# Rolling the expert-tile loops: unrolled steps under nested branches become register loops on four engines

## The chip, the cores and the metric

The kernel runs on one core of one Trainium2 chip. The metric is the device time in microseconds (us); the figure for the kernel before is the median of 3 runs. All other times come from one profiled execution. Engines: PE is TensorE (PEld its weight loads), DVE is VectorE, ACT is ScalarE, POOL is GpSimd, SP is SyncE, which issues nearly all DMAs. A "q" behind a name (PEldq, SPq) means an instruction of that engine's sequencer: a register operation, a branch, a wait or a DMA issue.

## The reference

One layer of a decoder trunk for 272 prompt tokens (256 and 16 meta tokens) and 32 sample tokens. The first part (a combined input projection, a convolution branch, a gated-delta branch) is not touched. The change lies in the mixture of experts that follows:

```python
def moe(xn, w_router, b_router, w_up, b_up, w_down, b_down):
    logits = (xf @ w_router + b_router).astype(f32)      # 32 experts
    top_v, top_i = lax.top_k(logits, TOP_K)              # 4 of 32 for each token
    gates = jax.nn.softmax(top_v, axis=-1)
    ...                                                  # rows grouped by expert
    def expert_block(args):
        xblk, e = args
        hmid = xblk @ w_up[e] + b_up[e]                  # 1024 -> 2048
        hg = jnp.minimum(hmid[:, :D_FF], SWIGLU_LIMIT)
        hl = jnp.clip(hmid[:, D_FF:], -SWIGLU_LIMIT, SWIGLU_LIMIT)
        act = hg * jax.nn.sigmoid(SWIGLU_ALPHA * hg) * (hl + 1.0)
        return act @ w_down[e] + b_down[e]               # 1024 -> 1024
```

Everything is float32. An expert's weights are 8 MB (up) and 4 MB (down).

## The kernel before

The 288 tokens that leave the layer (`T - META`) make 1152 pairs of token and expert. They are sorted by expert and cut into tiles of `SL = 32` slots; each of the `NE = 32` experts has at least one tile, and `nx` more tiles are needed for the experts with more than 32 pairs. `nx` is computed on the chip and lies in `info_i[0]`; it is at most `XB = 35`. In this execution 51 tiles run (3264 matmuls of L1242, 64 to a tile), so `nx` is 19. Tiles are numbered `b` = 0 to 50 and always run in that order.

**Weights.** The sync engine (L462) loads the experts in turn: `wup[k]` (1 MB, L437) and `wdn[k]` (0.5 MB, L440) for k = 0 to 7. There is one buffer for each k. A load for the next expert waits until the last tile of this expert has used that chunk (`up_used`, `down_used`); which tile that is, it reads from `info_i`.

**A tile step on PE** (`tile_step`, L1290): two register loads that say how many landings to wait for (`landed_for`, L1263), the bias (`up_bias`, L1228), the first half of the up product (L1242), the turn of the previous tile's activations (L1219), the gather of the next tile's rows (L1210), the previous tile's down product (L1254), the second half of the up product (L1242), the turn of the gathered rows (L1219), and the previous tile's addition into the output (`combine`, L1276 and L1280, in the trace 16 and 8 pairs of weight load and matmul). DVE, ACT and POOL have tile steps of their own that wait on PE's semaphores and prepare masks, activations and copies.

**Control flow.** On each of the four engines tile 1 and what is before it are written out. Then tiles 2 to 27 (`FIXED = 28`) are unrolled by a Python loop with constant `b`. Tiles 28 to 62 are unrolled too, each in an `If(nx > b - FIXED)` that is nested in the one before, so that the first that fails jumps to the end of all of them. Three tiles with `b = nx + 28` to `nx + 30` in a register and a last written-out tile follow. With `nx` = 19 the If at tile 47 fails and the code of 16 tile steps is jumped over. The kernel has register loops (`Fori`) elsewhere, for instance on PE at L765 and L789 (two passes each; a pass is one of the 8 rounds of the input projection, L737), on DVE at L1822.

`Fori(a, b)` emits a register that is set, one pass of the body, an addition, and a compare-and-branch back to the body's start.

Of the kernel before, what the change touches and what calls it, by code (L numbers as in the profile page):

```python
# [35 lines left out]
NE = 32  # L36
# [3 lines left out]
W = D // G  # L40
XB = ((T - META) * TOPK - NE) // SL
NT = NE + XB
NMORE = -(-(T - META) // SL) - 1
LAST = 4
FIXED = NE - LAST
N_INFO = 1 + NT + NE
HALF = 512
V_ROUND = 2
EPS = 1e-6
# [61 lines left out]
def build(nc, a):  # L111
    ctx = ExitStack()
    with ctx:
# [23 lines left out]
        temps = sb("temps", [P, 5 * 1024])  # L137
# [3 lines left out]
        def small(n, dt=F32):  # L141
            v = misc[:, off[0]:off[0] + n]
            off[0] += n
            return v if dt == F32 else v.bitcast(dt)
# [14 lines left out]
        ekd = small(8)  # L159
        iota_t = small(max(NT + 4, SL))  # L160
        iota_e = iota_t[:, 0:NE]
        info_i = small(N_INFO, I32)
        brt = small(32)
        mx8 = small(24).rearrange("p (c n) -> p c n", c=3)
        ix8 = small(24, U32).rearrange("p (c n) -> p c n", c=3)
# [105 lines left out]
        off0 = temps[:, 2336:2339].unsqueeze(2)  # L271
        cmp = temps[:, 3072:3072 + NE * NMORE].rearrange("p (e m) -> p e m", m=NMORE)
        ixf = temps[:, 2400:2424].rearrange("p (c n) -> p c n", c=3)
        info = temps[0:1, 2464:2464 + N_INFO]
        tcmp = zs[:, :, :].rearrange("p k n -> p (k n)")[:, 0:(NT + 1) * NE].rearrange("p (t e) -> p t e", e=NE)
        etab = temps[:, 2160:2160 + NT + 1]

# [201 lines left out]
        def _(pool):  # L479
# [168 lines left out]
            def selected(b):  # L648

                if not first(b):  # L650
                    pool.wait_ge(s["bias_used"], b)
                gt_(sel[0:NE * G], qsel[0:NE * G], selcol[0:NE * G, bass.ds(b, 1)].to_broadcast((NE * G, P)), ALU.mult  # L652
                    ).then_inc(s["sel_ready"], 1)

            def choose(b):

                pool.wait_ge(s["p_ready"], b)
                pool.wait_ge(s["match_ready"], b)
                gt_(psum2, peq[:, :, 0:2, :], peq[:, :, 2:4, :], ALU.add).then_inc(s["match_used"], 1)  # L659
                pool.wait_ge(s["match_used"], b)  # L660
                pool.wait_ge(s["gathered"], b)
                gt_(pmat, psum2[:, :, 0, :], psum2[:, :, 1, :], ALU.add).then_inc(s["p_ready"], 1)
# [3 lines left out]
            choose(1)  # L666
            pool.wait_ge(s["tab_ready"], 1)
            selected(1)
            for b in range(2, FIXED):
                choose(b)  # L670
                selected(b)
            nx = pool.value_load(info_i[0:1, 0:1], min_val=0, max_val=XB)
            with ExitStack() as more:
                for b in range(FIXED, FIXED + XB):
                    more.enter_context(pool.If(nx > b - FIXED))
                    choose(b)
                    selected(b)
            for i in range(LAST - 1):
                b = nx + (FIXED + i)
                choose(b)  # L680
                selected(b)
            choose(nx + (NE - 1))
            selected(nx + (NE - 1))

# [2 lines left out]
        def _(pe):  # L687
# [602 lines left out]
            def tile_step(b):  # L1290
                prev = b - 1
                now_in, prev_in = landed_for(b), landed_for(prev)
                up_bias(b)
                up(b, range(0, 4), now_in)
                turn_act(prev)
                gather(b + 1)
                down(prev, range(KC), prev_in)
                up(b, range(4, KC), now_in)
                turn_xg(b + 1)
                combine(prev)  # L1300
# [58 lines left out]
            spread_choice()  # L1359
            start_h()  # L1360
            combine(0)
            for b in range(2, FIXED):
                tile_step(b)
            nx = pe.value_load(info_i[0:1, 0:1], min_val=0, max_val=XB)
            with ExitStack() as more:
                for b in range(FIXED, FIXED + XB):
                    more.enter_context(pe.If(nx > b - FIXED))
                    tile_step(b)
            for i in range(LAST - 1):
                b = nx + (FIXED + i)  # L1370
                tile_step(b)
            b, prev = nx + (NE - 1), nx + (NE - 2)
            now_in, prev_in = landed_for(b), landed_for(prev)
            up_bias(b)
# [23 lines left out]
        def _(act):  # L1398
# [325 lines left out]
            sigmoid(0)  # L1724
            tile_step(1)
            copy_choice()
            for b in range(2, FIXED):
                tile_step(b)
            nx = act.value_load(info_i[0:1, 0:1], min_val=0, max_val=XB)
            with ExitStack() as more:  # L1730
                for b in range(FIXED, FIXED + XB):
                    more.enter_context(act.If(nx > b - FIXED))
                    tile_step(b)
            for i in range(LAST - 1):
                b = nx + (FIXED + i)
                tile_step(b)
            copy_actt(nx + (NE - 2))
            sigmoid(nx + (NE - 1))
            copy_actt(nx + (NE - 1))
# [18 lines left out]
        def _(dve):  # L1758
# [3 lines left out]
            def then(ins):  # L1762

                n[0] += 1
                ins.then_inc(s["dve_chain"], 1)
                dve.wait_ge(s["dve_chain"], n[0])
# [545 lines left out]
            then(v.tensor_reduce(etab.unsqueeze(2), tcmp, AX.X, ALU.add))  # L2312
            then(v.tensor_scalar(etab, etab, float(NE - 1), None, ALU.min))
            v.tensor_scalar(selcol[:, 1:NT + 1], etab[:, 1:NT + 1], ecol, None, ALU.is_equal)
            then(v.tensor_scalar(info[:, 1:1 + NT], etab[0:1, 0:NT], 16.0, 16.0, ALU.mult, ALU.add))
            v.tensor_copy(info_i[0:1, 1:1 + NT], info[:, 1:1 + NT]).then_inc(s["tab_ready"], 1)

# [21 lines left out]
            def take_y(b):  # L2339
                dve.wait_ge(s["down_used"], b * KC + KC)  # L2340
                v.tensor_copy(ysb, y_bank).then_inc(s["y_ready"], 1)  # L2341
# [33 lines left out]
            place_choice(0)  # L2375
            choice(1)
            place_choice(1)
            for b in range(2, FIXED):
                tile_step(b)
            nx = dve.value_load(info_i[0:1, 0:1], min_val=0, max_val=XB)  # L2380
            with ExitStack() as more:
                for b in range(FIXED, FIXED + XB):
                    more.enter_context(dve.If(nx > b - FIXED))
                    tile_step(b)
            for i in range(LAST - 1):
                b = nx + (FIXED + i)
                tile_step(b)
            take_y(nx + (NE - 2))
            choice(nx + (NE - 1))
            activate(nx + (NE - 1), None)  # L2390
# [41 lines left out]
```

## Time and profile before

| | |
|---|---|
| median of 3 runs | 1554.18 us (1554.1 to 1557.44) |
| the profiled execution | 1554.18 us, its span 1552.4 us |
| PE busy | 1369.8 us (88%) |
| PE matmuls, weight loads | 12283, 12284 |
| DVE, ACT, POOL busy | 41%, 14%, 17% |
| DMA | 466.19 MB, mean 300 GB/s |
| granted TensorE clock, mean | 0.944 |

The span is the time from the first to the last instruction of the program; the run's own time is 1.8 us more. The tiles of the experts take the part from 553 us on. A group of the trace gives the busy time of instructions from one line, the mean of one, and the idle time ahead of them with what ended it. "issue" stands for idle time in which the engine waited for nothing that the profile shows.

### The profile page before, as it was taken

The numbers are of one execution on the slowest core, as the hardware profiler recorded it, in microseconds if no ns is written. First come the engines' busy times: TensorE is split into PE (matmuls) and PEld (weight loads), VectorE is DVE, ScalarE is ACT, GpSimd is POOL, SyncE is SP. The second block draws the span as 40 slices with busy tenths as digits, with TensorE's granted clock in tenths as the row PEclk, the third lists the DMA queues.
The fourth block names the chain that finished last, engine by engine and source line by source line (L and its number), as shares of the span: only waits on it lengthen the run. The fifth ranks groups of instructions, "written<-read, shape, count | busy, mean of one in ns | idle before, by whom it ended". The sixth has DMA issues, their size and how long they took to land.

```text
span 1552.4 us, 31165 instructions
## 1 busy us (share of the span) xinstructions
PE 1369.8 (88%) x12283; PEld 720.0 (46%) x12284; DVE 637.1 (41%) x1422; ACT 211.5 (14%) x560; POOL 269.0 (17%) x321
## 2 busy tenths in 40 slices
PE   7999999999898989769999997797797997977876
PEld 5778777778787434223333332332242332322322
DVE  2999755553572252214242422221232332221222
ACT  2111242414240111000000000000000000000001
POOL 2008700224220010102121211110111111110100
PEclk9999999999999999889999998998898999998997
DMA  8888678304027689999969999999999999999796
GB/s 189 123 174 133 103 117 129 114 9 110 1 103 251 254 356 416 417 414 399 404 282 368 401 415 411 416 416 412 413 409 407 410 400 414 411 412 414 307 410 267
DMA packets 136204, 466.19 MB, mean 300 GB/s; under 512 B 12334, under 2 KB 67254, under 8 KB 103271
## 3 DMA queue, kind: packets, MB, share of 16 engines
q1 hardware_dynamic: 135839, 463.37, 83.4%
q8 instruction: 99, 1.62, 0.4%
q0 software_dynamic: 48, 0.85, 0.2%
q14 instruction: 26, 0.21, 0.0%
q10 hardware_dynamic: 192, 0.13, 0.0%
HBM read 457.84 MB, written 7.34 MB: 300 GB/s over the span
## 4 chain that ended last, share of the span: by engine, by line
PE 63%; DMA 17%; DVE 5%; issue 5%; SPq 4%; POOL 3%; DVEq 1%; ACT 0%; POOLq 0%
PE psum L1242 18%; DMA arena<-in_w_up 16%; PE psum L1254 9%; PE psum L737 9%; PE psum L1210 5%; PE psum L1228 3%; PE psum L1276 3%; DVE acc L1814 3%; PE psum L1129 2%; PE psum L1219 2%; SPq L440 2%; PE psum L1137 2%; PE psum L820 2%; SPq L437 2%; POOL acc L535 2%
## 5 line engine op out<-in xcount | busy, mean ns | idle before, releaser
L1242 PE MATMUL psum<-arena,gate 128*32 128x512 f32 x3264 | 408.4, 631 | 124.5 <-DMA arena<-in_w_up 124.5
L2341 DVE COPY gate<-psum 128x256 f32<-128x256 f32 x51 | 21.7, 425 | 655.3 <-PE psum L1254 655.3
L1242 PEld LDWEIGHTS psum<-arena,gate 128*32 128x32 f32 x3264 | 97.9, 112 | 392.9 <-issue 285.4
L737 PE MATMUL psum<-arena 128*128 128x304 f32 (+1 forms) x1024 | 262.6, 419 | 3.4 <-DMA arena<-in_w_in 1.9
L737 PEld LDWEIGHTS psum<-arena 128*128 128x128 f32 x1024 | 196.5, 192 | 67.2 <-issue 2.4
L1254 PE MATMUL psum<-arena,gate 128*32 128x256 f32 x3264 | 189.5, 384 | 2.8 <-DMA arena<-in_w_down 1.8
L659 POOL TENSOR_TENSOR qkv<-qkv 128x192 f32<-128x192 f32 x50 | 80.8, 1616 | 632.6 <-DVE qkv L2303 632.6
L1254 PEld LDWEIGHTS psum<-arena,gate 128*32 128x32 f32 x3264 | 100.9, 110 | 87.2 <-issue 22.0
L1814 DVE SCALAR_TENSOR_TENSOR acc<-arena,pcol,acc x240 | 126.3, 608 | 0.0
L1210 PE MATMUL psum<-qkv 128*32 128x256 f32 (+1 forms) x1224 | 86.2, 396 | 0.7 <-DVE qkv L2266 0.7
L1697 ACT ACTIVATE gate<-psum 128x256 f32<-128x256 f32 x51 | 19.5, 383 | 477.9 <-PE psum L1219 477.9
L2347 DVE SCALAR_TENSOR_TENSOR qkv<-gate,qkv 128x1152 f32<-128x1152 f32 x51 | 72.1, 1414 | 4.7 <-ACT gate L1718 4.7
L1701 ACT ACTIVATE gate<-gate 128x256 f32<-128x256 f32 x51 | 21.2, 417 | 367.3 <-DVE gate L2328 367.3
L652 POOL TENSOR_TENSOR qkv<-qkv 128x128 f32<-128x128 f32 x51 | 20.6, 404 | 257.9 <-PE psum L1228 161.6
L1228 PE MATMUL psum<-qkv 128*128 128x512 f32 x102 | 59.0, 661 | 7.1 <-issue 6.8
L1219 PEld LDWEIGHTS psum<-ident,gate 128*128 128x128 f32 x204 | 21.0, 144 | 91.2 <-issue 89.6
L1276 PE MATMUL psum<-gate,qkv 32*128 32x256 f32 x800 | 57.3, 400 | 0.0
L2349 DVE TENSOR_TENSOR qkv<-qkv 128x576 f32<-128x576 f32 x51 | 51.7, 1013 | 1.8
L1210 PEld LDWEIGHTS psum<-qkv 128*32 128x32 f32 (+1 forms) x1224 | 30.0, 110 | 42.2 <-issue 33.7
L1219 PE MATMUL psum<-ident,gate 128*128 128x128 f32 x204 | 46.3, 310 | 0.7 <-ACT gate L1693 0.5
L1814 DVE SCALAR_TENSOR_TENSOR qkv<-arena,pcol,qkv 128x272 f32 (+3 forms) x144 | 42.4, 370 | 0.0
L1276 PEld LDWEIGHTS psum<-gate,qkv 32*128 32x128 f32 x800 | 36.1, 184 | 10.4 <-issue 9.3
(419 smaller groups left out, 1287.8 us busy)
## 6 DMA issues: line engine op xcount, KB each, us to landing
arena<-in_w_up SPq DMA_DIRECT2D x256, 1024.0 KB, 12.1
arena<-in_w_down SPq DMA_DIRECT2D x256, 512.0 KB, 8.6
arena<-in_w_in SPq DMA_DIRECT2D x32, 1024.0 KB, 10.5
arena<-in_w_conf_out SPq DMA_DIRECT2D x4, 1024.0 KB, 5.1
arena<-in_state_dn_S SPq DMA_DIRECT2D x8, 512.0 KB, 7.3
arena<-in_w_dn_out SPq DMA_DIRECT2D x1, 4096.0 KB, 14.3
out_ss<-arena SPq DMA_DIRECT2D x8, 512.0 KB, 6.2
arena<-in_w_out SPq DMA_DIRECT2D x1, 4096.0 KB, 17.1
```

Of the source, the lines that this page charges most:

```text
L437: sp.dma_start(wup[k], w_up_v[:, e, k, :]).then_inc(up_in[k], 16)
L659: gt_(psum2, peq[:, :, 0:2, :], peq[:, :, 2:4, :], ALU.add).then_inc(s["match_used"], 1)
L737: last = mm(bank[2 * (j % 2) + f][:, 0:cols.stop - cols.start], wring[:, slot, k, P * half:P * (half + 1)], rhs[:, k, cols], start=(k == 0 ...
L1210: last = mm(bank[0][SL * q:SL * (q + 1), 0:W], pmat[0:HROWS[c], c, :], xn2[0:HROWS[c], c, W * q:W * (q + 1)], start=(c == 0), stop=(c == 2 ...
L1219: last = nc.tensor.transpose(dst[:, P * i:P * (i + 1)], src[:, P * i:P * (i + 1)], ident[:])
L1228: last = mm(bank[2][:], sel[0:NE * G], flat, start=True, stop=False, skip_group_check=True)
L1242: last = mm(hidden(q)[v], xgT[:, i, SL * q0:SL * (q0 + 1)], parts(wup[k], q)[v], start=False, stop=(k == KC - 1), skip_group_check=True)
L1254: last = mm(y_bank[SL * q:SL * (q + 1), :], actT[:, i, SL * q0:SL * (q0 + 1)], wdn[k][:, W * q:W * (q + 1)], start=(k == 0), stop=(k == KC ...
L1276: last = mm(h_bank[q][:, W * c:W * (c + 1)], left[rows, n_cols(c)], right[rows, :], start=False, stop=True, skip_group_check=True)
L1814: last = stt(out, src(tap), weight(tap), out, ALU.mult, ALU.add)
L2347: stt(pgtmp, dest_row, slotcol[:, bass.ds(b, 1)], gate_row, ALU.is_equal, ALU.mult).then_inc(s["chosen"], 1)
L2349: v.tensor_tensor(pgtmp[:, 0:2 * N2], pgtmp[:, 0:2 * N2], pgtmp[:, 2 * N2:4 * N2], ALU.add).then_inc(s["chosen"], 1)
```

## The change

The unrolled tile steps become register loops on PE, ACT, DVE and POOL; SP is untouched.

- Tiles 2 to 15 run in `Fori(2, HEAD)` with `HEAD = 16`.
- Then `Fori(0, MID)` with `MID = 15`: each pass `i` loads its tile number from a new table in `info_i` (`O_MID + i`), runs one tile step, and then runs an inner `Fori(0, EXTRA)` with `EXTRA = 3`, whose body is one more tile step under `If(i + j * MID < nx)`.
- The last tile stays written out; `LAST` falls from 4 to 1.
- DVE builds the table in 11 small instructions on one partition, ahead of `tab_ready`. Entry `i` is `i` plus the number of extra tiles that passes before `i` have run.

The tiles, their order, and the work in each stay as they are. With `nx` = 19 passes 0 to 3 run three tiles each (16 to 27), passes 4 to 14 two each (28 to 49).

```diff
+HEAD = NE // 2
-LAST = 4
-FIXED = NE - LAST
+LAST = 1
+MID = NE - HEAD - LAST
+EXTRA = -(-XB // MID)
+O_MID = 1 + NT + NE
...
@@ PE (ACT and DVE alike; POOL with choose(b), selected(b) in place of tile_step(b))
-            for b in range(2, FIXED):
+            with pe.Fori(2, HEAD) as b:
                 tile_step(b)
             nx = pe.value_load(info_i[0:1, 0:1], min_val=0, max_val=XB)
-            with ExitStack() as more:
-                for b in range(FIXED, FIXED + XB):
-                    more.enter_context(pe.If(nx > b - FIXED))
-                    tile_step(b)
-            for i in range(LAST - 1):
-                b = nx + (FIXED + i)
+            with pe.Fori(0, MID) as i:
+                b = pe.value_load(info_i[0:1, bass.ds(i + O_MID, 1)], min_val=0, max_val=XB + MID - 1) + HEAD
                 tile_step(b)
+                with pe.Fori(0, EXTRA) as j:
+                    with pe.If(i + j * MID < nx):
+                        tile_step(b + j + 1)
...
@@ DVE, ahead of tab_ready
+            for j in range(EXTRA):
+                last = v.tensor_scalar(extra[:, :, j], iota_t[0:1, 0:MID], 0.0, None, ALU.mult)
+            then(last)
+            for j in range(EXTRA):
+                last = v.tensor_scalar(extra[:, :, j], extra[:, :, j], info[:, 0:1], -float(MID * j), ALU.add, ALU.add)
+            then(last)
+            then(v.tensor_scalar(extra, extra, 0.0, None, ALU.max))
+            then(v.tensor_tensor(extra, extra, iota_t[0:1, 0:MID].unsqueeze(2).to_broadcast((1, MID, EXTRA)), ALU.min))
+            then(v.tensor_reduce(info[:, O_MID:O_MID + MID].unsqueeze(2), extra, AX.X, ALU.add))
+            then(v.tensor_tensor(info[:, O_MID:O_MID + MID], info[:, O_MID:O_MID + MID], iota_t[0:1, 0:MID], ALU.add))
+            v.tensor_copy(info_i[0:1, O_MID:O_MID + MID], info[:, O_MID:O_MID + MID])
```

## Rows read from the trace of the kernel before

**Rows 1.** The page: PE's instruction queue, the chain by engine, two groups of PE.

```profile
q8 instruction: 99, 1.62, 0.4%
...
PE 63%; DMA 17%; DVE 5%; issue 5%; SPq 4%; POOL 3%; DVEq 1%; ACT 0%; POOLq 0%
...
L1242 PE MATMUL psum<-arena,gate 128*32 128x512 f32 x3264 | 408.4, 631 | 124.5 <-DMA arena<-in_w_up 124.5
...
L737 PE MATMUL psum<-arena 128*128 128x304 f32 (+1 forms) x1024 | 262.6, 419 | 3.4 <-DMA arena<-in_w_in 1.9
```

**Rows 2.** By stretch (us): length, PE, PEld, DVE, ACT, POOL busy; clock, DMA share, GB/s.

```profile
707.00:924.00 217.00, 217.00 (x2540) 84.86 (x2532) 79.39 (x154) 16.56 (x42) 39.11 (x41) 1.00 0.94 376
924.00:1100.00 176.00, 134.55 (x1461) 48.43 (x1464) 45.46 (x88) 9.47 (x24) 22.97 (x25) 0.90 1.01 414
1100.00:1431.00 331.00, 284.59 (x3105) 103.30 (x3108) 96.65 (x187) 20.11 (x51) 47.96 (x51) 0.92 1.01 410
...
1443.00:1463.00 20.00, 13.72 (x129) 4.84 (x132) 2.07 (x6) 1.18 (x3) 0.48 (x2) 0.83 0.59 233
```

**Rows 3.** PE in order of time, 1100 to 1431: start, length; 17 rows L1228.

```profile
1136.43 1.13 PE L1228 MATMUL psum<-qkv 128*128 128x512 f32 x2
...
1152.07 1.10 PE L1228 MATMUL psum<-qkv 128*128 128x512 f32 x2
...
1183.22 1.13 PE L1228 MATMUL psum<-qkv 128*128 128x512 f32 x2
...
1213.46 1.13 PE L1228 MATMUL psum<-qkv 128*128 128x512 f32 x2
...
1429.05 1.12 PE L1228 MATMUL psum<-qkv 128*128 128x512 f32 x2
```

**Rows 4.** PE's sequencer, 1134 to 1138 us: ns min/median/max, first and last start.

```profile
L1367 PEldq COMPARE_BRANCH  x1: 65/65/65, 1134.9 to 1134.9; - x1
...
L1263 PEldq TENSOR_LOAD <-misc x2: 294/296/297, 1135.0 to 1135.6; - x2
...
L1225 PEldq EVENT_SEMAPHORE  x1: 51/51/51, 1136.3 to 1136.3; - x1
```

**Rows 5.** The same steps at 795 to 799 and 1483 to 1487 us.

```profile
L1263 PEldq TENSOR_LOAD <-misc x2: 296/302/308, 796.7 to 797.3; - x2
...
L1225 PEldq EVENT_SEMAPHORE  x1: 51/51/51, 798.0 to 798.0; - x1
...
L1263 PEldq FUSED_REGOPS  x3: 51/151/151, 1483.9 to 1485.0; - x3
...
L1225 PEldq FUSED_REGOPS  x1: 47/47/47, 1485.3 to 1485.3; - x1
```

**Rows 6.** PE's sequencer in the whole span: the loop L765, the Ifs L1367.

```profile
L765 PEldq FUSED_REGOPS  x2: 50/50/50, 85.0 to 116.6; - x2
L765 PEldq ALU_OP  x2: 32/32/32, 116.2 to 147.2; - x2
L765 PEldq COMPARE_BRANCH  x2: 76/154/232, 116.3 to 147.3; - x2
...
L1367 PEldq COMPARE_BRANCH  x20: 65/65/6071, 1059.4 to 1443.1; - x20
```

**Rows 7.** DMA: 94 to 149 us (the only queue listed), then 1440 to 1460 us.

```profile
q1 hardware_dynamic: 8536, 8.61, 90.3%
...
q8 instruction: 4, 0.07, 1.3%
```

**Rows 8.** PE's weight loads in order of time across the failed If.

```profile
1450.98 0.50 PEld L1228 LDWEIGHTS psum<-qkv 128*128 128x128 f32 x2 [6.76 <-issue]
...
1469.81 0.30 PEld L1228 LDWEIGHTS psum<-qkv 128*128 128x128 f32 x2 [0.43 <-DVE gate L2334]
```

**Rows 9.** DVE in order of time, 548 to 562 us.

```profile
559.32 0.18 DVE L2315 TENSOR_SCALAR temps<-temps 1x67 f32<-1x67 f32 x1
```

**Rows 10.** PE in order of time, waits for weights in tile 1.

```profile
569.26 1.07 PE L1242 MATMUL psum<-arena,gate 128*32 128x512 f32 x8 [1.43 <-DMA arena<-in_w_up]
```

More of the change, by code:

```diff
@@ L42 @@
 NT = NE + XB
+HEAD = NE // 2
 NMORE = -(-(T - META) // SL) - 1
-LAST = 4
-FIXED = NE - LAST
-N_INFO = 1 + NT + NE
+LAST = 1
+MID = NE - HEAD - LAST
+EXTRA = -(-XB // MID)
+O_MID = 1 + NT + NE
 HALF = 512
@@ L161, in build @@
         iota_e = iota_t[:, 0:NE]
-        info_i = small(N_INFO, I32)
+        info_i = small(O_MID + MID, I32)
         brt = small(32)
@@ L273, in build @@
         ixf = temps[:, 2400:2424].rearrange("p (c n) -> p c n", c=3)
-        info = temps[0:1, 2464:2464 + N_INFO]
+        info = temps[0:1, 2464:2464 + O_MID + MID]
+        extra = temps[0:1, 2464 + O_MID + MID:2464 + O_MID + (1 + EXTRA) * MID].rearrange("p (i j) -> p i j", j=EXTRA)
         tcmp = zs[:, :, :].rearrange("p k n -> p (k n)")[:, 0:(NT + 1) * NE].rearrange("p (t e) -> p t e", e=NE)
@@ L668, in _ @@
             selected(1)
-            for b in range(2, FIXED):
+            with pool.Fori(2, HEAD) as b:
                 choose(b)
@@ L672, in _ @@
             nx = pool.value_load(info_i[0:1, 0:1], min_val=0, max_val=XB)
-            with ExitStack() as more:
-                for b in range(FIXED, FIXED + XB):
-                    more.enter_context(pool.If(nx > b - FIXED))
-                    choose(b)
-                    selected(b)
-            for i in range(LAST - 1):
-                b = nx + (FIXED + i)
+            with pool.Fori(0, MID) as i:
+                b = pool.value_load(info_i[0:1, bass.ds(i + O_MID, 1)], min_val=0, max_val=XB + MID - 1) + HEAD
                 choose(b)
                 selected(b)
+                with pool.Fori(0, EXTRA) as j:
+                    with pool.If(i + j * MID < nx):
+                        choose(b + j + 1)
+                        selected(b + j + 1)
             choose(nx + (NE - 1))
@@ L1361, in _ @@
             combine(0)
-            for b in range(2, FIXED):
+            with pe.Fori(2, HEAD) as b:
                 tile_step(b)
             nx = pe.value_load(info_i[0:1, 0:1], min_val=0, max_val=XB)
-            with ExitStack() as more:
-                for b in range(FIXED, FIXED + XB):
-                    more.enter_context(pe.If(nx > b - FIXED))
-                    tile_step(b)
-            for i in range(LAST - 1):
-                b = nx + (FIXED + i)
+            with pe.Fori(0, MID) as i:
+                b = pe.value_load(info_i[0:1, bass.ds(i + O_MID, 1)], min_val=0, max_val=XB + MID - 1) + HEAD
                 tile_step(b)
+                with pe.Fori(0, EXTRA) as j:
+                    with pe.If(i + j * MID < nx):
+                        tile_step(b + j + 1)
             b, prev = nx + (NE - 1), nx + (NE - 2)
@@ L1726, in _ @@
             copy_choice()
-            for b in range(2, FIXED):
+            with act.Fori(2, HEAD) as b:
                 tile_step(b)
             nx = act.value_load(info_i[0:1, 0:1], min_val=0, max_val=XB)
[L1730 to L1735, printed above, removed]
+            with act.Fori(0, MID) as i:
+                b = act.value_load(info_i[0:1, bass.ds(i + O_MID, 1)], min_val=0, max_val=XB + MID - 1) + HEAD
                 tile_step(b)
+                with act.Fori(0, EXTRA) as j:
+                    with act.If(i + j * MID < nx):
+                        tile_step(b + j + 1)
             copy_actt(nx + (NE - 2))
@@ L2377, in _ @@
             place_choice(1)
-            for b in range(2, FIXED):
+            with dve.Fori(2, HEAD) as b:
                 tile_step(b)
             nx = dve.value_load(info_i[0:1, 0:1], min_val=0, max_val=XB)
[L2381 to L2386, printed above, removed]
+            with dve.Fori(0, MID) as i:
+                b = dve.value_load(info_i[0:1, bass.ds(i + O_MID, 1)], min_val=0, max_val=XB + MID - 1) + HEAD
                 tile_step(b)
+                with dve.Fori(0, EXTRA) as j:
+                    with dve.If(i + j * MID < nx):
+                        tile_step(b + j + 1)
             take_y(nx + (NE - 2))
```

## The prediction

> **What bounds the kernel now.** I read the page first: the chain that ended last is 63% PE and 17% DMA, and its largest PE line, the up product L1242, lost 124.5 us waiting for `w_up` [rows 1]. So PE and the weight loads take turns, and the question is where each of them leads. The windows by stretch answer it [rows 2]. From 707 to 924 us PE is busy for all of its 217 us and the DMAs move 376 GB/s: PE leads. From 924 to 1100 PE idles 41 of 176 us at 414 GB/s: the loads lead. From 1100 to 1431 PE idles 46 of 331 us at 410 GB/s: both are close to their limit. The third view is PE in order of time [rows 3]. The bias matmul L1228 opens each tile; from one to the next it takes 15.6 us where PE runs free (1136.43 to 1152.07) and about 30 us where it waits for weights (1183.22 to 1213.46). Of the 16 distances in that stretch 12 are 15.6 to 15.8 us. An expert's 12.6 MB (8 and 4 MB above) at 414 GB/s take 30.4 us, two free tiles 31.2 us: experts with two tiles are paced by PE with less than 1 us to spare, those with one by the loads.
>
> So what counts is how PE gets from one tile to the next. There its sequencer (the part that fetches instructions and passes them on) does two register loads, 0.65 us each with what belongs to them, and some steps more, while PE still works off 24 queued pairs of weight load and matmul (L1276, L1280). In the nested Ifs the branch starts at 1134.9, the two loads at 1135.0 and 1135.6, the wait of L1225 at 1136.3 [rows 4], and the matmul L1228 at 1136.43 [rows 3]: nothing is left over. In the constant part the same steps run from 796.7 to 798.0 without a branch, and in the register part from 1483.9 to 1485.3 [rows 5]; the tile distance is 15.59 us in all three. So the cover is 1.5 to 1.6 us, the constant part uses 1.4 and the others all of it. What the change adds to this passage lengthens the tile one for one wherever PE leads.
>
> **Part by part.**
>
> *The failed If goes.* Of 20 branches of L1367, 19 took 65 ns and the last 6071 ns [rows 6]: it jumps over 16 tile steps, to code that has to be brought in. PE's instruction queue moved 4 packets around it [rows 7], and the weight loads stood idle for 6.76 us before L1228 [rows 8]. From 1443 to 1463 us the DMA share is 0.59 [rows 2], so 0.41 x 20 = 8 us of load time is lost for good. The inner Ifs jump over one tile step at a time instead. Gain: 8 us (at most the 9.5 us by which the next two tiles come late, worked out under rival A, at least 5, if other waits fill part of it).
>
> *Tiles 2 to 15 in a loop.* At L765 the sequencer takes an addition (start 116.2), a branch back (116.3, 232 ns) and a register step (116.6) before it is in the body again [rows 6]: 0.5 us. The body's register forms use up the rest of the cover [rows 5], so each passage grows by 0.45 us (bounds 0.2, if the addition is covered, and 0.6). Before 707 us the waits for weights hide it. From 707 us on 8 passages (tiles 8 to 15) show: 3.6 us.
>
> *The outer loop.* Into a pass: a table load (0.65 us, like those of L1263 [rows 4]), 0.1 for its address, and 0.5 for the step back. *The inner loop.* It makes three passes whatever happens. One that runs a tile costs 0.3 for the compare and the set-up and 0.4 for the step back; one that skips costs 0.1 for the compare, 0.3 for a branch taken (like the 232 ns) and 0.4 back. From an outer tile to the extra one behind it that gives 0.35 us, from one extra tile to the next 0.6. From the last extra tile to the next pass it is 0.4 + 0.5 + 0.75 plus the skips: one skip (passes 0 to 3) makes 2.2 us, two (passes 4 to 14, 0.75 and 0.6) make 3.0. The cover is already spent, so all of it is added. Bounds: 0.6 and 1.4 times these, for the steps whose price is read from a neighbour.
>
> What shows: in 707 to 924 us the entry (1.3 us with the second load of `nx`) and tiles 17 to 21, 0.35 + 0.6 + 2.2 + 0.35 + 0.6 = 4.1: 5.4 us. In 924 to 1100 us nothing: PE idles 41 us against some 8 added, and the loads run at their ceiling. In 1100 to 1431 us eight outer passages and nine inner ones, 24 + 3.2 = 27 us; 12 of 16 distances are free running, but the first two-tile expert behind a waiting one has loads queued ahead, so I take two thirds, 18 us (bounds: half and all). After 1431 us 0.35 + 3.0 = 3.3 us; the last tile waits for its weights anyway.
>
> *DVE's table.* 11 instructions like the 0.18 us of L2315 [rows 9] delay `tab_ready` by up to 2 us. PE then still waits 1.43 us for `w_up` in tile 1 and for more after it [rows 10]: 0, or 0.5 if that cover is missed. The loops of DVE, ACT and POOL get the same 1 to 3 us in each passage. DVE is busy 97 of 331 us there, ACT 20, POOL 48 [rows 2], and each of them waits for PE's products many us after its passage: 0.
>
> *Is the code at hand when a loop goes back?* This decides more than all above. A tile step is about 375 instructions (2540 and 2532 in 217 us [rows 2] make 364 in 15.59 us, and some 11 of the sequencer); 1.62 MB in 99 packets [rows 1] for some 25,000 instructions makes 64 bytes each and some 256 to a packet. The loop of L765 is longer than a packet: its round has 128 of the 1024 matmuls of L737 [rows 1], as many weight loads, and some steps of the sequencer. So its return at 116.3 goes back over a packet's border, and yet from 94 to 149 us q8 moved nothing [rows 7], and the branch took 232 ns. Tiles 2 to 15 go back 1.5 packets, the inner loop 1.5, the outer loop 3.0. The rows show a return over one border to be free; the 1.5 packets are near to that, for the 3.0 they show nothing. I take them all as free.
>
> **Sum.** 3.6 + 5.4 + 18 + 3.3 - 8 = 22 us. Span 1552.4 + 22 = 1574.7, and 1.8 around it: 1576 us. The profiled execution has the median's own time, so this stands against 1554.18 as it is: 1.4% slower. Its own range: 1560 (0.6 times the steps, half showing) to 1592 (1.4 times).
>
> **The rivals.**
>
> *A: the outer return has to fetch.* The outer pass with its inner body is two tile steps and some 20 instructions, 770, or 49 KB. If PE keeps fewer than four packets behind it, 14 returns each pay what the failed If paid: from 1429.05 [rows 3] to 1450.98 and on to 1469.81 [rows 8] the distances are 21.9 and 18.8 us, 6.3 and 3.2 over 15.6, together 9.5. Two thirds of 133 us show, 89 us: 1665 (1640 to 1690). For it: the 6071 ns. Against: that jump went 16 tile steps, 23 packets, ahead; this one goes 3 back over code just run. The Trainium skill (Runtime: NRT & Kernel Launch, Instruction fetch mechanics) says that a taken branch to outside the current two pages forces a fetch; by that rule this rival holds, and the return of tiles 2 to 15 might pay as well. The row that bears on it is L765's 232 ns [rows 6], a return over one packet's border without a fetch; it can't tell two pages from more. The same section gives PE an instruction memory of 128 KiB, in which 49 KB would fit; the forecast would then hold.
>
> *B: the inner returns fetch too.* 30 of them at 6 us and more on PE, two thirds of 180 us on top of A: 1785 or above.
>
> *C: faster.* The loads' queue takes up nearly all that PE loses. PE's idle 46 us over the 17 tiles of 1100 to 1431 us are 2.7 us a tile, the added steps 1.6. If none of them showed, there and in the free stretch, the failed If alone would count: 1546. It decides as soon as less than 8 us shows. Against: from 707 to 924 us there is no idle time to take it up.
>
> *D: no change.* A third of the steps shows, 10 us, against the 8: 1550 to 1559.
>
> **How the numbers follow.** Forecast 0.53, A 0.25, B 0.05, C 0.08, D 0.09. Slower by over 0.3% (4.7 us, what a measurement can tell here): forecast, A and B, 0.83; within it 0.09; faster 0.08. The range from 1553 to 1670 takes D and most of A; B, C and A's tail stay out.
>
> **What would show it.** L1228 to L1228 at 16.0 us in tiles 8 to 15, 18.5 us into a new pass where PE runs free, 16 within one. Idle of PEld before L1228 marked "issue" of 0.4 to 3 us and never 6. q8 with far fewer than 99 packets, some 30: if it has more than 70, A or B holds, and the branch of the outer loop takes microseconds. The far jump's gap gone. Wrong would be: tile distances still 15.6 us behind a loop's return, which means that the cover is longer than I read.

## The result, and the profile after

| | before | after |
|---|---|---|
| median of 4 runs each, us | 1554.64 (1554.1 to 1557.44) | 1590.87 (1590.17 to 1597.44) |
| span of the profiled execution, us | 1552.4 | 1588.8 |
| PE busy, us | 1369.8 | 1385.0 |
| PE's idle time before L1242, now L1244, for `w_up`, us | 124.5 | 91.3 |
| PE's idle time before L1228, now L1230, marked "issue", us | 6.8 | 62.4 |

The change makes the kernel 2.4% slower: ratio 1.0239, 95% interval 1.0209 to 1.0269. The forecast was 1576, 1.4%. The sign was right, and so was the place at which the time is lost. The size was short by 14 us: 1590.87 lies at the upper end of the forecast's own range (1560 to 1592). The 1554.64 is the median of four runs, the 1554.18 above that of three of them.

The page of the kernel after, with the lines that answer to [rows 1]:

```profile
q8 instruction: 30, 0.49, 0.1%
...
L1244 PE MATMUL psum<-arena,gate 128*32 128x512 f32 x3264 | 416.0, 644 | 91.3 <-DMA arena<-in_w_up 91.3
...
L1230 PE MATMUL psum<-qkv 128*128 128x512 f32 x102 | 59.7, 669 | 62.9 <-issue 62.4
```

Three numbers of this page nearly balance the 36.4 us of span. The bias product L1230, the first of each tile, waits 62.4 - 6.8 = 55.6 us more for PE's own sequencer. PE waits 33.2 us less for weights, presumably since a later tile finds more of them landed. And the same 12283 matmuls keep PE busy for 15.2 us more. 55.6 - 33.2 + 15.2 = 37.6. The third number is rough as a price: the first kernel below (run pe_unrolled) has 7.5 us more busy time than the kernel before and takes no longer.

PE in order of time, after (start, length; in brackets the idle time before it). Answers to [rows 3]:

```profile
703.86 1.12 PE L1230 MATMUL psum<-qkv 128*128 128x512 f32 x2 [0.49 <-issue]
...
736.05 1.12 PE L1230 MATMUL psum<-qkv 128*128 128x512 f32 x2 [0.44 <-issue]
752.19 1.12 PE L1230 MATMUL psum<-qkv 128*128 128x512 f32 x2 [0.48 <-issue]
...
832.84 1.12 PE L1230 MATMUL psum<-qkv 128*128 128x512 f32 x2 [0.48 <-issue]
850.34 1.12 PE L1230 MATMUL psum<-qkv 128*128 128x512 f32 x2 [1.85 <-issue]
...
933.66 1.12 PE L1230 MATMUL psum<-qkv 128*128 128x512 f32 x2 [0.84 <-issue]
...
1101.67 1.12 PE L1230 MATMUL psum<-qkv 128*128 128x512 f32 x2 [0.53 <-issue]
...
1152.50 1.12 PE L1230 MATMUL psum<-qkv 128*128 128x512 f32 x2 [0.49 <-issue]
1171.35 1.12 PE L1230 MATMUL psum<-qkv 128*128 128x512 f32 x2 [3.19 <-issue]
1189.23 1.12 PE L1230 MATMUL psum<-qkv 128*128 128x512 f32 x2 [0.53 <-issue]
...
1290.36 1.12 PE L1230 MATMUL psum<-qkv 128*128 128x512 f32 x2 [3.12 <-issue]
1306.55 1.12 PE L1230 MATMUL psum<-qkv 128*128 128x512 f32 x2 [0.53 <-issue]
...
1469.59 1.84 PE L1230 MATMUL psum<-qkv 128*128 128x512 f32 x2 [3.18 <-issue]
```

Each distance is a price. A return in the loop of tiles 2 to 15: 752.19 - 736.05 = 16.14, 0.55 over 15.59. The entry to the outer loop: 850.34 - 832.84 = 17.50, 1.9 over. From an outer tile to the extra one behind it: 1306.55 - 1290.36 = 16.19, 0.6 over. An outer passage with two skipped inner passes: 1171.35 - 1152.50 = 18.85, 3.26 over. The distance behind that, 1189.23 - 1171.35 = 17.88, is another 1.69 longer than the 16.19 of the same kind of passage. The clock differs between the two, by stretch (columns as in [rows 2]):

```profile
1168.00:1171.00 3.00, 0.16 (x4) 0.00 (x0) 0.56 (x2) 0.00 (x0) 0.00 (x0) 1.00 1.03 421
1171.00:1173.00 2.00, 1.65 (x10) 0.60 (x14) 0.00 (x0) 0.00 (x0) 0.34 (x1) 0.97 0.38 154
1173.00:1175.00 2.00, 2.00 (x16) 0.43 (x9) 0.00 (x0) 0.00 (x0) 0.05 (x1) 0.50 0.00 0
1175.00:1177.00 2.00, 2.00 (x16) 0.52 (x12) 0.00 (x0) 0.00 (x0) 0.00 (x0) 0.67 0.88 270
1177.00:1185.00 8.00, 8.00 (x118) 3.53 (x114) 1.64 (x4) 0.77 (x2) 0.44 (x1) 1.00 1.00 419
...
1291.00:1295.00 4.00, 4.00 (x35) 0.96 (x33) 0.00 (x0) 0.00 (x0) 0.40 (x1) 1.00 1.01 426
```

PE did next to nothing from 1168 to 1171 us. Until just before 1173 the granted clock is still at its 2.4 GHz level. From 1173 to 1175 it is 0.50, the 1.2 GHz level, and by 1177 it is back. The means of the three stretches (0.97, 0.50, 0.67) make 3.4 us at 0.50, and half of 3.4 us is the 1.7 us lost. From 1173 to 1175 the DMAs stood still too; the sync engine's next load of `w_up` waited 8.5 us here for PE's up product to free its buffer. Behind the idle 3.12 us at 1290.36 the clock stayed at 1.00, and the next distance is the plain 16.19.

The same start times, set against those of the kernel before, tell where the 36.4 us arose. Three rows of before that were not shown yet, in order of time (tiles 7, 21 and 29):

```profile
704.70 1.13 PE L1228 MATMUL psum<-qkv 128*128 128x512 f32 x2
...
923.03 1.12 PE L1228 MATMUL psum<-qkv 128*128 128x512 f32 x2
...
1090.42 1.12 PE L1228 MATMUL psum<-qkv 128*128 128x512 f32 x2
```

Tile 7 starts 0.8 us earlier than before (703.86 to 704.70), tile 21 10.6 later (933.66 to 923.03), tile 29 11.2 later (1101.67 to 1090.42), and tile 46 40.5 later (1469.59 to the 1429.05 of [rows 3]). The end is 36.4 later. So tiles 8 to 21 cost 11.5 us, tiles 22 to 29 0.6, tiles 30 to 46 29.3, and behind them 4.1 come back.

PE's sequencer ahead of 1171.35 (ns min/median/max, first and last start; two views), which answers to [rows 4]:

```profile
L1370 PEldq COMPARE_BRANCH  x3: 86/218/218, 1166.6 to 1168.3; - x3
...
L1371 PEldq COMPARE_BRANCH  x2: 214/218/221, 1167.1 to 1167.9; - x2
...
L1367 PEldq COMPARE_BRANCH  x1: 208/208/208, 1168.5 to 1168.5; - x1
...
L1368 PEldq TENSOR_LOAD <-misc x1: 316/316/316, 1168.9 to 1168.9; - x1
...
L1265 PEldq TENSOR_LOAD <-misc x2: 298/306/313, 1169.7 to 1170.5; - x2
```

The inner loop's return and two skipped passes (L1370, L1371) run from 1166.6 to 1168.4, the outer return (L1367) at 1168.5, the table load (L1368) at 1168.9, and the two loads that were there before (L1265) at 1169.7 and 1170.5. Nothing in it is slow: no branch takes more than 0.22 us. It is just long (4.8 us to 1171.35), and it begins when some 1.6 us of matmuls are left. The outer return in the whole span, 14 taken and the last not:

```profile
L1367 PEldq COMPARE_BRANCH  x15: 76/208/208, 898.2 to 1540.1; - x15
```

### The profile page after: what moved, and what is told of

Read it like the earlier page. It is cut to its first block, busy times and chain, and to the rows that moved or that the text cites. A ratio compares the mean times of both kernels' runs of the same rounds, so it can differ in the third digit from the quotient of the medians.

```text
span 1588.8 us, 33204 instructions
## 1 busy us (share of the span) xinstructions
PE 1385.0 (87%) x12283; PEld 726.2 (46%) x12284; DVE 638.3 (40%) x1434; ACT 211.6 (13%) x561; POOL 269.0 (17%) x322
## 4 chain that ended last, share of the span: by engine, by line
PE 63%; DMA 16%; issue 7%; DVE 6%; SPq 4%; POOL 3%; DVEq 1%; ACT 0%; POOLq 0%
PE psum L1244 18%; DMA arena<-in_w_up 15%; PE psum L1256 9%; PE psum L739 8%; PE psum L1212 5%; PE psum L1230 3%; PE psum L1278 3%; DVE acc L1814 2%; PE psum L1131 2%; PE psum L1221 2%; SPq L443 2%; PE psum L1139 2%; PE psum L822 2%; POOL acc L538 2%; SPq L440 1%
## 5 line engine op out<-in xcount | busy, mean ns | idle before, releaser
L1244 PE MATMUL psum<-arena,gate 128*32 128x512 f32 x3264 | 416.0, 644 | 91.3 <-DMA arena<-in_w_up 91.3
L1244 PEld LDWEIGHTS psum<-arena,gate 128*32 128x32 f32 x3264 | 100.3, 114 | 365.4 <-issue 266.0
L1230 PE MATMUL psum<-qkv 128*128 128x512 f32 x102 | 59.7, 669 | 62.9 <-issue 62.4
L1221 PEld LDWEIGHTS psum<-ident,gate 128*128 128x128 f32 x204 | 21.1, 145 | 91.9 <-issue 90.2
L1230 PEld LDWEIGHTS psum<-qkv 128*128 128x128 f32 x102 | 15.4, 190 | 86.3 <-issue 71.1
L1221 PE MATMUL psum<-ident,gate 128*128 128x128 f32 x204 | 46.4, 311 | 0.8 <-ACT gate L1694 0.5
L1814 DVE SCALAR_TENSOR_TENSOR qkv<-arena,pcol,qkv 128x272 f32 (+3 forms) x144 | 42.4, 368 | 0.0
## 6 DMA issues: line engine op xcount, KB each, us to landing
arena<-in_w_in SPq DMA_DIRECT2D x32, 1024.0 KB, 10.6
```

The lines of the kernel that those rows point to most:

```text
L1221: last = nc.tensor.transpose(dst[:, P * i:P * (i + 1)], src[:, P * i:P * (i + 1)], ident[:])
L1230: last = mm(bank[2][:], sel[0:NE * G], flat, start=True, stop=False, skip_group_check=True)
L1244: last = mm(hidden(q)[v], xgT[:, i, SL * q0:SL * (q0 + 1)], parts(wup[k], q)[v], start=False, stop=(k == KC - 1), skip_group_check=True)
L1814: last = stt(out, src(tap), weight(tap), out, ALU.mult, ALU.add)
```

## The experiments

Ten kernels. The theory: TensorE's sequencer has about 1.55 us of cover at the border between two tiles, it was all used, and every added step there lengthens the tile one for one. What the notes below call a distance is that from the bias product of one tile to that of the next. Rivals: the loops of the other engines or VectorE's table; the fetching of code; branches that cost PE time wherever they stand. All ratios are to the kernel before on the same chip.

### PE's control flow put back (run pe_unrolled)

```diff
@@ PE alone, in the changed kernel
-            with pe.Fori(2, HEAD) as b:
+            for b in range(2, 28):
                 tile_step(b)
...
+            # nested Ifs and three last steps, as before
```

> The changed kernel with TensorE's control flow put back: static steps 2 to 27, nested Ifs, three steps behind them. ScalarE, VectorE, GpSimd, the table of first tiles and its copy to SBUF stay as in the changed kernel. My theory is that all of the 36 us is lost on TensorE at the passages from tile to tile, so this should take 1552 to 1558 us, as before. The rival, that the loops of the other engines or VectorE's eight added operations carry part of it, gives more: every tile that waits for a late VectorE or ScalarE shows in the idle time before the first matrix product of a tile, and the time lands between 1560 and 1591.

1553.95 us, ratio 0.9996 (0.9976 to 1.0016). The idle time before the bias product is 6.9 us in two waits, as before. The whole loss is PE's. The loops on ScalarE, VectorE and GpSimd and the table cost nothing that this run can tell (its interval is 0.2% wide to either side).

### One skipped pass fewer (run extra2)

```diff
-EXTRA = -(-XB // MID)
+EXTRA = 2
```

> The changed kernel with an inner loop of two passes in place of three (the number of extra tiles here still fits), so each outer pass from the first on has one skipped pass fewer: 15 skipped inner passes go. My theory prices a skipped pass by the difference of outer passages with two and one skipped, 0.8 us, and adds about 1.7 us for each fall of the clock behind an idle stretch of over 3 us. 9 or 10 of the skipped passes lie where TensorE sets the pace, 7 to 8 us, and most of the seven clock falls go with them, up to 12 us more: 1571 to 1582. If only the count of loops matters and not the skipped branches: 1589 to 1592.

1578.16 us, ratio 1.0157 (1.0134 to 1.018): 12.7 us less than the change. PE in order of time:

```profile
1133.99 1.12 PE L1230 MATMUL psum<-qkv 128*128 128x512 f32 x2 [2.34 <-issue]
1151.87 1.12 PE L1230 MATMUL psum<-qkv 128*128 128x512 f32 x2 [0.52 <-issue]
1169.84 2.07 PE L1230 MATMUL psum<-qkv 128*128 128x512 f32 x2 [2.32 <-issue]
```

The idle time at an outer passage is 2.32 to 2.34 us in place of 3.1 to 3.2: 0.8 us for a skipped pass, as priced. But the clock still falls behind these shorter idle stretches (17.88 from 1133.99 to 1151.87), so that part of the expectation missed. Of the eight outer passages behind 1100 us that no weight wait follows at once, six are still followed by such a distance, against seven in the changed kernel. That the time fell into the expected range all the same is in part luck. The idle time marked "issue" is 50.1 us in all against 62.4: 12.3 us for 15 skipped passes.

### A loop for tiles 2 to 27, the Ifs kept (run head_only)

```diff
@@ the kernel before, all four engines
-            for b in range(2, FIXED):
+            with pe.Fori(2, FIXED) as b:
                 tile_step(b)
```

> The kernel before with a single loop for tiles 2 to 27 on all four engines and the nested Ifs and last steps as before. Per passage this costs the loop's return alone, 0.54 us by the periods of tiles 8 to 15 of the changed kernel. It shows for the about fourteen tiles from 8 to 21 where TensorE sets the pace, and is hidden behind the wait for weights in tiles 22 to 29 and ahead of tile 8: 14 times 0.54 is 7.6 us, so 1560 to 1564. The rival, that a loop is paid only through the clock it lets fall, gives 1555 to 1557, as no idle stretch here is over 1 us.

1562.7 us, ratio 1.0059 (1.0037 to 1.0081). The distances of tiles 8 to 21 are 16.12 us, the idle time before each 0.45 to 0.49, and these 14 passages come to 7.4 us; the ratio is worth 9.2 (5.8 to 12.6). A plain register loop around tile steps, its code all at hand, costs 0.5 us a round here.

### One loop, nothing else (run flat)

```diff
@@ the kernel before, all four engines: no If, no last steps, no table
             nx = pe.value_load(info_i[0:1, 0:1], min_val=0, max_val=XB)
+            with pe.Fori(2, nx + (NE - 1)) as b:
+                tile_step(b)
```

> The kernel before with one loop over tiles 2 to the last but one on all four engines, its end read from the number of extra tiles; no If, no table, no inner loop, so no skipped pass and no far jump. My theory: 0.54 us for each of about 30 passages where TensorE sets the pace (14 in tiles 8 to 21, some 17 behind tile 30), 16 us, less some 6 to 8 us of the far jump that falls away: 1559 to 1566, and no clock falls. The rival, that a loop by itself costs what the change cost, gives 1575 or more.

1553.72 us, ratio 0.9995 (0.998 to 1.001): 5 to 12 us under the expectation. The distances are the 16.1 us expected. The far jump was undersized: its two distances of 21.9 and 18.8 us (worked out under rival A) both become 16.15. That is worth 9.6 us against 15.59, not 6 to 8. PE in order of time, tiles 46 to 48 of this kernel:

```profile
1436.02 1.12 PE L1219 MATMUL psum<-qkv 128*128 128x512 f32 x2 [0.45 <-issue]
1452.16 1.12 PE L1219 MATMUL psum<-qkv 128*128 128x512 f32 x2 [0.48 <-issue]
1468.31 1.12 PE L1219 MATMUL psum<-qkv 128*128 128x512 f32 x2 [0.49 <-issue]
```

The larger part of the miss lies in what showed. Tiles 8 to 21 cost 7.4 us more than before, as expected. But tiles 30 to 46, whose 17 passages were put at 9 us, took only 2.4 more: their waits for `w_up` shrank (45.5 us for 54.7). Tiles 22 to 29, where the weight loads lead, even took 1.9 us less than before in its profiled execution, though each passage got longer, and the part from tile 50 to the end 3.4 less. The run with the Ifs kept shows no such gain in tiles 22 to 29; what it comes from stays open.

### The loop's head moved under cover (run rotated)

```diff
@@ PE, in the kernel with one loop
+            open_tile(2)                     # up_bias(b), up(b, range(0, 4))
             with pe.Fori(2, nx + (NE - 1)) as b:
-                tile_step(b)
+                close_tile(b)                # the rest of tile_step(b), from turn_act on
+                open_tile(b + 1)
```

> The single loop of run flat, but on TensorE the loop's head is moved from the border between two tiles to behind the first half of the up product. The second half of one tile, its combine, and the bias and first half of the next are now one round. There 32 pairs of weight load and matrix product have just been issued (against the few short ones of the combine), so the sequencer should have more cover: the same queue of some 24 pairs is 2.7 us there, against 1.5 to 1.6 us at the border. The passage with two register loads (1.3 us) and the loop's return (0.5 us) needs 1.9 us and should be hidden. My theory: distances of 15.6 us again where TensorE sets the pace, 0.54 us less than in run flat for some 30 tiles, 16 us: 1536 to 1543, 1% faster than the kernel before. The rival, that the return costs the engine time wherever it stands, gives 1550 to 1558 and distances of 16.1 us.

1535.16 us, ratio 0.9874 (0.9857 to 0.989). This is the fastest kernel of the study: 19 us under the one before and 56 under the change, with code as short as the change's (28 instruction packets). PE in order of time, tiles 46 to 48:

```profile
1421.37 1.12 PE L1219 MATMUL psum<-qkv 128*128 128x512 f32 x2
1436.96 1.12 PE L1219 MATMUL psum<-qkv 128*128 128x512 f32 x2
1452.56 1.13 PE L1219 MATMUL psum<-qkv 128*128 128x512 f32 x2
```

No bracket: nothing idles before the bias product any more, and the distances are 15.6 us. Inside the tiles 3.0 us of idle time are left, in five waits that each follow a wait for weights. The branch is the same 0.21 us, the same number of times. What differs is its place and that of the register loads, of which a round now has one more: one at the border, two behind the return. So what the single loop lost is cover and not branches. Of the 19 us against the kernel before, 9.6 are the far jump, which a single loop does not have.

### The changed kernel's nest, under the same cover (run nest_rotated)

```diff
@@ PE, in the changed kernel; `open_tile(2)` ahead of both loops
             with pe.Fori(0, MID) as i:
                 b = pe.value_load(...) + HEAD
-                tile_step(b)
+                close_tile(b)
+                open_tile(b + 1)
                 with pe.Fori(0, EXTRA) as j:
                     with pe.If(i + j * MID < nx):
-                        tile_step(b + j + 1)
+                        close_tile(b + j + 1)
+                        open_tile(b + j + 2)
```

> The changed kernel with all its loops, Ifs and table loads, and TensorE's loop heads moved behind the first half of the up product, as in run rotated. Nothing is taken out. If the cover there is 2.7 us, a passage needs 1.3 us for its register loads and then 0.4 to 0.6 us within a pass (hidden), 2.2 us into one with one skip (0.8 us left over) and 3.0 us with two (1.6 us left over): some 13 us over ten passages where TensorE sets the pace. My theory: 1550 to 1566, the outer distances at 17.2 us and the inner ones at 15.6 us, clock falls fewer. If the loss lies in the branches themselves and not in what stands beside them: 1585 or more.

1585.1 us, ratio 1.0193 (1.0176 to 1.021). This missed by 19 us and more, and the time is the one that the rival gives, a loss in the branches themselves. The trace decides between them. The half that is about cover holds: inner passages and the loop of tiles 2 to 15 are at 15.6 us again, the idle stretches (now before the turn of the activations, L1221) add up to 32.4 us in place of 62.4, and the one looked at is 1.96 us, near the 1.6 forecast. PE in order of time, then by stretch:

```profile
1170.24 1.13 PE L1230 MATMUL psum<-qkv 128*128 128x512 f32 x2
...
1176.89 0.43 PE L1221 MATMUL psum<-ident,gate 128*128 128x128 f32 x2 [1.96 <-issue]
...
1191.11 1.12 PE L1230 MATMUL psum<-qkv 128*128 128x512 f32 x2
```

```profile
1178.10:1184.80 6.70, 6.70 (x66) 2.76 (x64) 0.00 (x0) 0.38 (x1) 0.00 (x0) 0.50 0.94 389
```

But the distance across it is 20.87 us, 5.28 over 15.59. 1.96 of that is idle time. The other 3.3 us are the clock, which stood at 0.50 for all of the 6.70 us from 1178.1, twice as long as the 3.4 us at 1173 of the changed kernel. Of the eight distances behind 1130 us that hold such an idle stretch and no weight wait, five are 20.8 to 20.9 us, one is 19.27 and two are 17.6. The clock's part of these is 5 x 3.3 + 1.7 = 18 us, near the 19 by which the expectation missed. Branches that cost time by themselves would lengthen the loop of tiles 2 to 15 too, which has a return in each round, and that is at 15.6. PE's busy time is 1411.4 us against 1369.8, more than in any other kernel here (1390.9 at most); this profiled execution was the slowest of the four (1591.72 us). Was the longer fall due to the place of the idle stretch? Run loads_mid8 asks this.

### Register loads without any loop: at the border, and under cover (runs loads_passage, loads_covered)

```diff
@@ PE's tile_step, in the kernel before
                 now_in, prev_in = landed_for(b), landed_for(prev)
+                if isinstance(b, int) and b >= 30 and b % 2 == 0:
+                    for _ in range(4):
+                        pe.value_load(info_i[0:1, 0:1], min_val=0, max_val=XB)
                 up_bias(b)
                 up(b, range(0, 4), now_in)
                 turn_act(prev)
```

> The kernel before, with four more register loads (of a value that is not used) on TensorE at the border into nine tiles, every second from 30 to 46. No loop, no added branch, no new code to bring in. At 0.65 us each this is 2.6 us, near to the outer passage of the changed kernel. If the loss comes from the time that the sequencer takes at the border, each of the nine costs 2.6 us where TensorE sets the pace, and a stretch at half clock follows some of them: 10 to 30 us, 1565 to 1585. If loops, branches or fetched code are needed for the loss: 1554 to 1557.

1578.26 us, ratio 1.0145 (1.0128 to 1.0162). No loop, no branch, no new code, and two thirds of the change's loss. PE in order of time:

```profile
1222.40 1.13 PE L1228 MATMUL psum<-qkv 128*128 128x512 f32 x2
1240.61 1.10 PE L1228 MATMUL psum<-qkv 128*128 128x512 f32 x2 [2.54 <-issue]
1256.17 1.12 PE L1228 MATMUL psum<-qkv 128*128 128x512 f32 x2
```

18.21 us into a tile with the loads, 15.56 into the next: 2.6 us added, 2.6 us lost. Here the clock stayed up. Of the six tiles with loads that no weight wait follows at once, two are like this, and behind the other four the next distance is 1.4 to 3.1 us longer than 15.6. The longest, and the clock in it:

```profile
1308.08 2.05 PE L1228 MATMUL psum<-qkv 128*128 128x512 f32 x2 [2.51 <-issue]
...
1326.72 1.12 PE L1228 MATMUL psum<-qkv 128*128 128x512 f32 x2
```

```profile
1309.00:1313.00 4.00, 4.00 (x18) 0.80 (x20) 0.00 (x0) 0.00 (x0) 0.40 (x1) 0.50 1.01 426
```

The second kernel has the same four loads behind `up(b, range(0, 4), now_in)`:

> The same four register loads in the same nine tiles, but behind the first half of the up product, where by my theory the queue holds 2.7 us of work: 2.6 us are hidden or nearly so, 1553 to 1558, and no stretch at half clock that the kernel before does not have. If a register load costs TensorE its time wherever it stands: as run loads_passage.

1558.76 us, ratio 1.0026 (1.0011 to 1.0041), a little over the range: some 4 us slower than the kernel before, and the interval leaves out 1. The idle time before the bias product is that of before (6.8 us in two waits); before the turn of the activations there are 1.9 us in three. The free-running distances between 1124 and 1310 us are 15.6 us again, but for one of 15.84. So four loads are free, or nearly so, at one place of a tile (4 us in nine tiles) and cost 24 us in all at another, some 4 us earlier in the same tile.

### Twice the loads under cover: an idle stretch inside a tile (run loads_mid8)

```diff
-                    for _ in range(4):
+                    for _ in range(8):
```

> Run loads_covered with eight added register loads in place of four, in the same nine tiles, behind the first half of the up product. This is to explain why run nest_rotated came out near to the changed kernel though its idle time halved. Eight loads at 0.64 us are 5.1 us against a cover of 2.7 to 2.9 us: the matrix engine should idle 2.2 to 2.4 us in each of the nine, as long as in run loads_passage. If the place of an idle stretch does not matter, this gives what loads_passage gave, 1574 to 1582. If the clock falls for longer behind an idle stretch inside a tile, as in run nest_rotated (its distance 20.87 us with 1.95 us idle, 5.3 us over 15.59), it gives more: 1585 to 1600, and distances of 20 to 21 us.

1594.09 us, ratio 1.0257 (1.0232 to 1.0281): 23.8 us idle in nine waits, as much as the kernel with four loads at the border (29.7 us with the 6.4 of the far jump), and 16 us slower than that. The profiled execution is the fastest of five, 1586.15 us, with a mean clock of 0.933; the other four have 0.922 to 0.931. PE in order of time (the bias product L1228 and the turn L1219), then by stretch:

```profile
1153.01 1.12 PE L1228 MATMUL psum<-qkv 128*128 128x512 f32 x2
...
1160.09 0.43 PE L1219 MATMUL psum<-ident,gate 128*128 128x128 f32 x2 [2.39 <-issue]
...
1171.05 1.13 PE L1228 MATMUL psum<-qkv 128*128 128x512 f32 x2
...
1237.15 1.13 PE L1228 MATMUL psum<-qkv 128*128 128x512 f32 x2
...
1244.27 0.43 PE L1219 MATMUL psum<-ident,gate 128*128 128x128 f32 x2 [2.42 <-issue]
...
1258.49 1.12 PE L1228 MATMUL psum<-qkv 128*128 128x512 f32 x2
```

```profile
1160.50:1171.00 10.50, 10.50 (x147) 4.61 (x146) 5.15 (x10) 1.18 (x3) 2.43 (x2) 1.00 0.92 366
1245.00:1251.50 6.50, 6.50 (x64) 2.50 (x60) 0.00 (x0) 0.51 (x2) 0.00 (x0) 0.50 0.45 156
```

Two tiles with the same idle stretch, 2.39 and 2.42 us. In the first the clock stays at 1.00 and the distance is 18.04. In the second it is at 0.50 for 6.50 us and the distance is 21.34. So this clock fall costs 3.3 us, where those of the changed kernel cost 1.7. Both sizes occur at both places, though. Inside a tile the idle 2.43 us at 1318.14 of this kernel are followed by the short fall (distance 19.72 us), and behind the border the fall at 1308 us of the kernel with four loads is a long one (18.64 us). Inside a tile most are long (three of four here, five of six in the nest), behind the border most are short (all seven of the changed kernel, three of four with the loads). Such falls took back the gain of the nest under cover. Why the same idle stretch lets the clock fall once and not the other time, and what makes a slow stretch short or long, these runs do not settle.

### How far back is code still at hand? (run long_bodies)

```diff
@@ PE, in the kernel before
-            for b in range(2, FIXED):
-                tile_step(b)
+            with pe.Fori(0, 3) as g:
+                for t in range(4):
+                    tile_step(g * 4 + (t + 2))
+            with pe.Fori(0, 2) as g:
+                for t in range(7):
+                    tile_step(g * 7 + (t + 14))
```

> The kernel before with TensorE's tiles 2 to 13 as a loop of three passes of four tile steps, and tiles 14 to 27 as a loop of two passes of seven. The first return goes back some 1500 instructions, 96 KB, 5.9 packets, the second some 2600, 168 KB, 10.3 packets. It tells how far back a return still finds its code; the changed kernel went back 3.0 packets at most. If 5.9 packets are kept, the branch of the first loop takes 0.21 us; if 10.3 are not, that of the second takes about 6 us, once, into tile 21, and the page shows some 87 instruction packets (99, less eight tile steps at 1.5 packets); if both are kept, 77. With rival A's rule of two kept pages both take about 6 us, and there are 99 packets as before.

1561.91 us (one run). 88 instruction packets. PE's sequencer in the whole span, both loops:

```profile
L1362 PEldq COMPARE_BRANCH  x3: 76/207/234, 671.9 to 812.5; - x3
...
L1365 PEldq COMPARE_BRANCH  x2: 79/3155/6231, 922.2 to 1068.8; - x2
```

The two returns over four tile steps (5.9 packets) take 0.21 and 0.23 us. The one over seven (10.3 packets) takes 6.23 us, and the bias product behind it waits 6.50 us. So rival A's price was real, and how far back PE's code is still at hand ends between 5.9 and 10.3 packets. The changed kernel went back 3.0. The Trainium skill (Runtime: NRT & Kernel Launch, Instruction fetch mechanics) gives PE 128 KiB of instruction memory, 2048 instructions, and these two returns, by estimate some 1500 and 2600 instructions long, lie on either side of it. The fetch that it expects of any taken branch out of the current two pages did not happen: by that rule both loops would have paid.

## Why the prediction was right, and what it undersized

**Right: code at hand.** 30 instruction packets as forecast, the L1367 of after takes 76 to 208 ns, and no idle time of 6 us is left. Rivals A and B would have needed microseconds in it.

**Right: what costs is PE's passage.** With PE's part put back the loss is gone; the other engines and the table were rightly put at nothing. The cover claim (1.5 to 1.6 us at the border, all used) is shown by the four loads that cost their whole length there and next to nothing (4 us in all for 24) under more matmuls.

**Right: where it shows.** From tile 22 to 29 I forecast 0 and 0.6 us came. For the stretch behind it I took two thirds of the steps, and by the sum below 0.69 came. That the share fits is in part luck: it was a guess, and in the kernel with one loop only 2.4 of 9 us of steps came in the same tiles.

**Undersized: nearly every step, by a little.** Loop return 0.55 us for 0.45; entry 1.9 for 1.3; outer to extra tile 0.6 for 0.35; extra to extra tile 0.9 for 0.6; outer passage 3.26 for 3.0. Base and extra tile together are 3.86 a pass for 3.35. For the 0.35 the trace of after shows why: ahead of 1306.55 the inner loop's set-up and compare take 0.4 us (1304.4 to 1304.8), about as priced, but the two loads behind them, which take their tile number from a register, take 1.6 us (1304.8 to 1306.4), where those of [rows 4] take 1.3. The term for tiles 8 to 21 was 3.6 + 5.4 = 9.0 and measured 11.5.

**Missed: the clock.** The term of 18 us for 1100 to 1431 us had no price for what PE does after it has idled. Of the six outer passages in that stretch that no weight wait follows at once, five are followed by a distance of 17.8 to 17.9 us in place of 16.19, as the one of 1171.35 above; that of 1290.36 is the sixth. This is 1.7 us each, 8.3 us.

**Miscounted.** Tiles 30 to 46 have nine outer and eight inner passages, not eight and nine. So the whole of the stretch's steps is 9 x 3.26 + 8 x 0.6 + 8.3 = 42.4 us where I had 27: 2.7 for the count, 4.3 for the prices, 8.3 for the clock. Of 42.4 us 29.3 came, 0.69; I had taken two thirds of 27.

**The end.** Behind tile 46 I counted one pass, 3.3 us. There are the passages into tiles 47 to 50, and the clock fell behind both outer ones (1469.59 and 1506.21): 2.20 + 3.24 + 2.28 + 2.31 = 10.03 us. The far jump is worth 9.58 us, as both kernels with a single loop show, not 8. This leaves 0.45, but from tile 50 to the end of the span it is 46.8 us in place of 51.4, 2.9 of the 4.6 in shorter waits for `w_up` (8.1 for 11.0). So 4.1 come back.

So 22 us became 36.4: 2.5 more in tiles 8 to 21, 0.6 in 22 to 29, 11.3 in 30 to 46 (29.3 against 18), 0.6 behind them (-4.1 against 3.3 - 8), less 0.8 by which the kernel was earlier at tile 7. The term that was mis-sized most is the one for 1100 to 1431 us.

## What to carry to other kernels

Before putting a loop around tuned steps, find the place in the body at which the sequencer is furthest ahead of its engine, and put the loop's head there, not where the source has its natural border. Here that turned the same loop from 0.5 us a round into nothing and made the kernel 1.3% faster than the unrolled one, half of it because the far jump is gone. A loop whose trip count is exact beats a nest with skipped passes: each skipped pass is 0.8 us of sequencer time for no work. And when a sum of small idle stretches is forecast on TensorE, add what the clock may take behind each: here 1.7 to 3.3 us behind idle stretches of 2 to 3 us.

## What the runs showed of the hardware

- **The clock fell behind idle stretches as short as 1.94 us** (1474.89 of the nest under cover, 0.50 from 1475), but not behind each: 3.12 us at 1290.36 of the changed kernel and 2.39 us at 1160.09 of the one with eight loads left it at 1.00. The slow stretch cost 1.7 us (3.4 us at 0.50) or 3.1 to 3.3 us (some 6.5 us at 0.50), and either occurred behind the border as well as inside a tile.
- **Branches on PE**: 65 to 86 ns when not taken, 207 to 234 ns when taken over up to 5.9 packets, 6.0 to 6.2 us where the branch leads out of what is at hand (the far jump ahead in seven kernels and the return over 10.3 packets alike). The Trainium skill (Advanced Engine Details and Errata, Control Flow Timing) gives a compare-and-branch some 108 ns; PE's measured values lie on both sides of it, and they decide.
- **A register load** with what belongs to it takes PE's sequencer 0.65 to 0.8 us (2.6 us for four at the border; 1169.7 to 1170.5 in the changed kernel), as much as three taken branches.
